# Output product by Strassen's scheme, with its weight sums formed in memory during the head loop

### What is the reference?

```python
def reference(x, mem, norm_g, w_in, ..., w_br_a, w_br_b, w_br_c, w_out, final_g):   # x: 1 x 512 x 2048, w_out: 2048 x 2048, all fp32
    u = rmsnorm(x, norm_g)
    proj = u @ w_in                                       # 2048 x (12 * 1024 + 16), split into ten parts, gates included
    p_a = (gated_deltanet(...) * silu(z_a)) @ w_br_a      # 8 heads, chunks along the sequence
    p_b = (s5_layer(...) * silu(z_b)) @ w_br_b
    p_c = (memory_cross_attention(...) * silu(z_c)) @ w_br_c
    merged = gates[0] * p_a + gates[1] * p_b + gates[2] * p_c      # 512 x 2048
    h = x + merged @ w_out
    return rmsnorm(h, final_g)
```

### What does the change do?

The output product uses Strassen's scheme in Winograd's form on halves of rows, inner dimension and columns: seven products instead of eight, each in units of one inner tile, 256 rows and 256 columns, so that a unit has 7 x 2 x 3 = 42 products of 256 columns and there are 4 x 8 units (1344 products). Products 2 and 3 of the last column group are taken at the very end (`last_row`). The sums of merged tiles are made by GpSimd (`merged_sums`). The sums of quarters of `w_out` are made in memory, in the tensor `weight_sums` (`forms_d`): 16 copies of 0.5 MB in the attention's loads and 16 more in the loads of rounds 4 to 7 (SyncE's queue), and 32 adding stores of 0.5 MB, four in each round (GpSimd's queue). The copies of a round wait for the adding stores of rounds before. The output product then loads seven pieces of 256 columns for each unit, four of them from `weight_sums`. GpSimd also adds the shared sums to the output rows and multiplies by the gains.

```diff
+        k.forms_d = nc.dram_tensor("weight_sums", [W, 4, W], F32, kind="Internal").ap()
...
+QC = 256
+GROUPS = D // (2 * QC)
+UNITS = GROUPS * KW
+ORDER = (1, 2, 3, 6, 7, 4, 5)
+FIRST = (3, 2, 6, 4, 5, 1, 7)
+SHARED = (1, 6, 7, 4, 5)
...
@@ sync_program
+    def copy_top_left(j, t, f):
+
+        rows = bass.ds(count(j, t * P, 2 * P), P)
+        sp.dma_start(k.forms_d[rows, f, :], k.w_out[rows, 0:W]).then_inc(k.sp_st, 16)
+
     def attention_loads(j):
         for b, (w, c0) in enumerate(((k.w_kv, 0), (k.w_kv, W), (k.w_in, QC0), (k.w_in, ZC0))):
             for t in range(2):
                 load_fm(k, sp, B_XA + 2 * b + t, 8, j, w, count(j, c0 + t * P, 2 * P))
+                if b > 1:
+                    copy_top_left(j, b - 2, (F_TOP, F_LEFT)[t])
...
+    def copy_sums(i, n):
+
+        if n == 0:
+            sp.wait_ge(k.sp_st, 16 * (2 * KW + 4 * (i - 4)))
+            sp.wait_ge(k.w_sums, 16 * 4 * (2, 4, 5, 6)[i - 4])
+        t = 4 * (i % 2) + n
+        new, old = (F_THREE, F_LEFT) if i < 6 else (F_ALL, F_THREE)
+        sp.dma_start(sums_of(k, t, new), sums_of(k, t, old)).then_inc(k.sp_st, 16)
+
     def mixer_loads(j, l=None):
         for b, c0 in enumerate(MIX_COLS):
+            if j[0] >= 4 and b in (1, 4, 5, 7):
+                copy_sums(j[0], (1, 4, 5, 7).index(b))
             if b == 2 and l:
                 decay_rows(l)
...
+    def output_weights(n):
+
+        g, t = divmod(n, KW)
+        s = n % 4
+        if n == 0:
+            sp.wait_ge(k.gb_st0, 8 * KW)
+            sp.wait_ge(k.gb_st1, 8 * KW)
+            sp.wait_ge(k.w_sums, 16 * 4 * HEADS)
...
+        sp.dma_start(k.wx[:, s, 0:1, :], quarters(k, t * P, g)[:, 1:2, :]).then_inc(k.w_in_half[s], 16)
...
+        sp.dma_start(k.wyr[s], k.forms_d[t * P:(t + 1) * P, :, g * QC:(g + 1) * QC]).then_inc(k.w_in_half[s], 16)
...
@@ pool_program
-    def mixer(j, l):
+    def mixer(j, l, r):
...
+        def add_weights(n):
+
+            if n == 0:
+                pool.wait_ge(k.sp_st, 16 * (2 * KW + 4 * max(r - 3, 0)))
+                wait(pool, k.w_sums, 16 * 4 * r)
+            t = 2 * r + n // 2 if r < 4 else 4 * (r % 2) + n
+            f = (F_TOP, F_LEFT)[n % 2] if r < 4 else F_THREE if r < 6 else F_ALL
+            top, left = (t + KW * (f in (F_LEFT, F_ALL))) * P, W * (f != F_LEFT)
+            pool.dma_start(sums_of(k, t, f), k.w_out[top:top + P, left:left + W], accum_op=ALU.add).then_inc(k.w_sums, 16)
+
...
-        if j: turn_back(0); arguments(2); turn_back(1); arguments(3); turn_back(2); turn_back(3)
+        if j:
+            add_weights(0)
+            turn_back(0)
+            arguments(2)
+            add_weights(1)
+            turn_back(1)
+            arguments(3)
+            add_weights(2)
+            turn_back(2)
+            turn_back(3)
+            add_weights(3)
...
     for i in range(2, HEADS):
-        mixer((i, -1), (i, -2))
+        mixer((i, -1), (i, -2), i - 1)
...
+    def merged_sums(i):
+
+        lo, hi, s = k.merged[:, i, :], k.merged[:, KW + i, :], k.sraw
+        tt = pool.tensor_tensor
+        tt(s[:, 0, i, :], lo[:, QC:S], hi[:, QC:S], ALU.subtract).then_inc(k.m_sum, 1)
...
@@ tensor_program
+    def product(n, p, last_x, last_y):
...
+        hi, lo = operand(p, t)
+        wh = k.wph[n % 2][:, PIECE[p], :]
+        wl = k.wxl[:, n % 4, PIECE[p], :] if PIECE[p] < 3 else k.wyl[n % 4][:, PIECE[p] - 3, :]
+        for i in range(2):
+            a, o = slice(i * P, (i + 1) * P), bank[:, i * QC:(i + 1) * QC]
+            mm = pe.matmul(o, hi[:, a], wh, start=t == 0 and i == 0, stop=False)
...
+            pe.matmul(o, hi[:, a], wl, start=False, stop=False)
+            mm = pe.matmul(o, lo[:, a], wh, start=False, stop=t == KW - 1 and i == 1)
...
+    for n in range(UNITS):
+        order = product_order(n)
...
+        for p in order:
+            product(n, p, last_x, last_y)
...
-    for c in range(4):
-        if c == 1:
-            pe.wait_ge(k.mrg, 2 * KD)
-        wait(pe, k.h_s, 4 * (c - 1))
-        for kb in range(4 if c < 3 else 2):
-            for half in range(2):
-                for m in range(NT):
-                    mm = output(c, kb, half, m)
```

More of the change, by code:

```diff
@@ L263, in build @@
         with ExitStack() as area:
[L264 to L268, removed]
+            with ExitStack() as a:
+                k.zv0 = sb(a, "zv0", [S])
+                k.zv1 = sb(a, "zv1", [S])
+                k.gg0 = sb(a, "gg0", [S])
+                k.gg1 = sb(a, "gg1", [S])
+            with ExitStack() as a:
+                k.wx = sb(a, "wx", [4, 3, QC])
+            k.wxl = sb(area, "wxl", [4, 3, QC], F32R)
+            with ExitStack() as a:
+                k.merged = sb(a, "merged", [KD, S])
+            k.hrow = sb(area, "hrow", [NT, D])
             with ExitStack() as b:
@@ L277, in build @@
                     k.yst = sb(a, "yst", [KW, S])
[L278 to L283, removed]
+            k.sxh = sb(area, "sxh", [3, KW, QC], F32R)
+            with ExitStack() as a:
+                k.sraw = sb(a, "sraw", [3, KW, QC])
+            k.sxl = sb(area, "sxl", [3, KW, QC], F32R)
+            k.fg = sb(area, "fg", [D])
+            k.ssq = sb(area, "ssq", [NT, 4])
         k.sp_waits, k.pe_waits, k.pool_waits, k.w_hi, k.w_lo = \
@@ L584, in sync_program @@
             for pair in range(2):
-                c = count((i, 0), 2 * pair * P, 4 * P)
+                c = count((i, 0), pair * W, 2 * P)
                 load_fm8(k, sp, B_BR + KW * n + pair, 2, (i, 0), k.branch_w[br], c, c + P)
-    with sp.Fori(0, 4) as i:
-        for kb in range(4):
-            load_tm(k, sp, B_OUT + kb, 4, (i, 0), k.w_out, 4 * kb, i * S)
-    for m in range(NT):
[L594 to L597, removed]
@@ new lines, in input_columns, with last_weights @@
+    def input_columns(g):
+        if g == 0:
+            sp.wait_ge(k.m_lo, operand_count("low", KW - 1))
+            sp.wait_ge(k.m_sum, 4 * KW)
+        wait(sp, k.xr_in, 64 * g)
+        for m in range(NT):
+            sp.dma_start(output_columns(k, [m], g), k.x[m * P:(m + 1) * P, :].rearrange("p (h c) -> p h c", h=2)[:, :, g * QC:(g + 1) * QC]).then_inc(k.xr_in, 16)
+    def last_weights(v):
+        sp.wait_ge(k.w_used, y_part(UNITS - 4 + v))
+        for i in range(2):
+            sp.dma_start(k.wyr[v][:, 2 * i:2 * i + 2, :], quarters(k, (KW + 4 + 2 * v + i) * P, GROUPS - 1)).then_inc(k.w_in_half[v], 16)
@@ new lines, in sync_program @@
+    for n in range(UNITS):
+        output_weights(n)
+        if n in (7, 9, 11, 13):
+            input_columns((n - 7) // 2)
+    for v in range(2):
+        last_weights(v)
+    for n, m in enumerate(TAIL_ROWS):
+        sp.wait_ge(k.x_scale, NT + n + 1)
+        sp.wait_ge(k.h_fg, 12 + 2 * n + 1)
+        sp.dma_start(k.out[m * P:(m + 1) * P, 0:W], k.hrow[:, m, 0:W]).then_inc(k.sp_st, 16)
+        sp.wait_ge(k.h_fg, 12 + 2 * n + 2)
+        sp.dma_start(k.out[m * P:(m + 1) * P, W:D], k.hrow[:, m, W:D]).then_inc(k.sp_st, 16)
@@ L606, with sums_of, output_columns, quarter @@
 BRANCHES = (0, 2, 1)
+F_TOP, F_THREE, F_ALL, F_LEFT = 0, 1, 2, 3
+def sums_of(k, t, f):
+    return k.forms_d[t * P:(t + 1) * P, f, :]
+TAIL_ROWS = (2, 3, 0, 1)
+def output_columns(k, rows, g):
+    v = k.hrow[:, rows[0], :] if len(rows) == 1 else k.hrow[:, rows[0]:rows[-1] + 1, :]
+    v = v.rearrange("p (h c) -> p h c" if len(rows) == 1 else "p m (h c) -> p m h c", h=2)
+    return v[:, :, g * QC:(g + 1) * QC] if len(rows) == 1 else v[:, :, :, g * QC:(g + 1) * QC]
+def quarter(k, rows, half, g):
+    a = half * W + g * QC
+    return k.hrow[:, 2 * rows:2 * rows + 2, a:a + QC]
+def halves(v):
+    return v.rearrange("p (i c) -> p i c", i=2)
 def pool_program(k, pool):
@@ L754, in pool_program, with row_gains, add_shared @@
     branch_load(1)
-    x_v = k.x.rearrange("(m p) c -> p m c", p=P)
+    def merged_sums(i):
+        lo, hi, s = k.merged[:, i, :], k.merged[:, KW + i, :], k.sraw
+        if i == 0:
+            pool.wait_ge(k.g_lo, 3 * KW)
+        tt = pool.tensor_tensor
+        tt(s[:, 0, i, :], lo[:, QC:S], hi[:, QC:S], ALU.subtract).then_inc(k.m_sum, 1)
+        pool.wait_ge(k.m_sum, 4 * i + 1)
+        tt(s[:, 1, i, :], s[:, 0, i, :], lo[:, 0:QC], ALU.subtract).then_inc(k.m_sum, 1)
+        tt(lo[:, QC:S], lo[:, 0:QC], lo[:, QC:S], ALU.subtract).then_inc(k.m_sum, 1)
+        pool.wait_ge(k.m_sum, 4 * i + 2)
+        tt(s[:, 2, i, :], hi[:, 0:QC], s[:, 1, i, :], ALU.add).then_inc(k.m_sum, 1)
+    def row_gains(g, m):
+        pool.wait_ge(k.h_sq, 4 * g + TAIL_ROWS.index(m) + 1)
+        o = output_columns(k, [m], g)
+        gain = k.fg[:, :].rearrange("p (h c) -> p h c", h=2)[:, :, g * QC:(g + 1) * QC]
+        pool.tensor_tensor(o, o, gain, ALU.mult).then_inc(k.h_fg, 1)
+    def add_shared(g, part):
+        last = g == GROUPS - 1
+        rows, half, v = ((0, 1, k.gk0), (1, 1, k.t3), (1, 0, k.t3), (0, 0, k.gk1))[part]
+        if part == 0:
+            pool.wait_ge(k.o_p1, g + 1)
+            pool.wait_ge(k.xr_in, 64 * (g + 1))
+        if last:
```

(278 more changed lines are left out.)

165 lines of the change are left out of this document (103 added, 62 removed).

### What does the profiler show before the change?

How to read it: one execution, slowest core, us unless ns; L and a number is a source line. 1 busy time by engine, 2 the same in 40 slices (tenths; PEclk the granted TensorE clock), 3 DMA queues, 4 the chain that set the end, 5 groups by cost and what they waited for, 6 DMA issues and landing times.

```text
span 2095.8 us, 30735 instructions
## 1 busy us (share of the span) xinstructions
PE 2067.8 (99%) x12124; PEld 1691.8 (81%) x12124; DVE 1267.3 (60%) x1779; ACT 804.7 (38%) x1055; POOL 744.7 (36%) x555
## 2 busy tenths in 40 slices
PE   7999999999999999999999999999999999999998
PEld 6799888888787787877878778777778888888886
DVE  6554353439688596885968959676433335454333
ACT  5433232353344533445334443453242222232223
POOL 0000000038576585765857658577201000100000
PEclk9999999999999999999999999999999999999999
DMA  8244343453343433434334343343356565553334
GB/s 258 61 127 135 102 134 91 114 135 91 104 116 94 121 97 104 115 95 120 97 104 114 96 117 100 104 117 102 103 169 207 173 184 150 180 151 110 112 123 149
DMA packets 382913, 260.63 MB, mean 124 GB/s; under 512 B 23769, under 2 KB 351810, under 8 KB 382146
## 3 DMA queue, kind: packets, MB, share of 16 engines
q1 hardware_dynamic: 364146, 203.16, 35.6%
q0 software_dynamic: 11408, 43.00, 5.9%
q10 hardware_dynamic: 7232, 12.72, 1.6%
HBM read 223.17 MB, written 27.28 MB: 119 GB/s over the span
## 4 chain that ended last, share of the span: by engine, by line
PE 94%; DVE 2%; DMA 1%; ACT 1%; issue 1%; POOLq 0%; ACTq 0%; DVEq 0%
PE bank L456 29%; PE bank L458 28%; PE bank L457 28%; PE bank L1097 1%; PE bank L979 1%; PE bank L991 1%; DMA yst<-s_out 1%; DVE wl L450 1%; PE bank L1046 0%; PE bank L1087 0%; PE bank L952 0%; PE bank L1035 0%; PE bank L1088 0%; PE bank L1077 0%; PE bank L1060 0%
## 5 line engine op out<-in xcount | busy, mean ns | idle before, releaser
L456 PE MATMUL bank<-uh,wh 128*128 128x512 f32 x2048 | 826.1, 403 | 2.9 <-DVE wl L450 2.7
L458 PE MATMUL bank<-uh,wl 128*128 128x512 f32 x2048 | 799.3, 390 | 0.0
L457 PE MATMUL bank<-ul,wh 128*128 128x512 f32 x2048 | 799.0, 390 | 0.0
L450 DVE TENSOR_TENSOR wl<-raw,wh 128x1024 fp32r<-128x1024 f32 x352 | 468.6, 1334 | 476.3 <-ACT wh L442 475.0
L442 ACT ACTIVATE wh<-raw 128x1024 fp32r<-128x1024 f32 x352 | 370.2, 1058 | 552.2 <-DMA raw<-in_w_in_dram 182.0
L456 PEld LDWEIGHTS bank<-uh,wh 128*128 128x128 f32 x2048 | 384.7, 188 | 90.5 <-issue 10.0
L458 PEld LDWEIGHTS bank<-uh,wl 128*128 128x128 f32 x2048 | 384.4, 188 | 83.5
L457 PEld LDWEIGHTS bank<-ul,wh 128*128 128x128 f32 x2048 | 385.2, 188 | 74.1 <-issue 1.9
L622 POOL DMA_DIRECT2D gated_c<-ox x8 | 4.3, 543 | 372.6 <-DVE ox L1808 371.9
L663 POOL TENSOR_TENSOR hr<-tcos,gr 128x512 f32<-128x512 f32 x32 | 51.7, 1615 | 199.4 <-DVE gi L2138 199.3
L1449 ACT ACTIVATE gk<-bank 128x512 f32<-128x512 f32 x48 | 28.7, 598 | 192.0 <-PE bank L458 192.0
(11 more groups left out here) (355 smaller groups left out, 2826.1 us busy)
## 6 DMA issues: line engine op xcount, KB each, us to landing
raw<-in_w_in_dram SPq DMA_DIRECT2D x224, 512.0 KB, 3.9
raw<-in_w_kv_mem_dram SPq DMA_DIRECT2D x32, 512.0 KB, 4.0
raw<-in_w_out_dram SPq DMA_DIRECT2D x32, 512.0 KB, 3.6
gates<-gk ACTq DMA_DIRECT2D x48, 256.0 KB, 4.3
gates<-gates POOLq DMA_DIRECT2D x24, 512.0 KB, 4.7
raw<-in_s_w_glu_dram SPq DMA_DIRECT2D x16, 512.0 KB, 4.0
raw<-in_w_br_c_dram SPq DMA_DIRECT2D x16, 512.0 KB, 3.9
raw<-in_w_br_a_dram SPq DMA_DIRECT2D x16, 512.0 KB, 4.0
```

The source lines that it names most:

```text
L450: dve.tensor_tensor(k.wl[slot][:, c], k.raw[slot][:, c], k.wh[slot][:, c].bitcast(F32), ALU.subtract).then_inc(k.w_lo, 1)
L456: pe.matmul(o, ah, bh, start=start, stop=False)
L457: pe.matmul(o, ah, bl, start=False, stop=False)
L458: return pe.matmul(o, al, bh, start=False, stop=stop)
```

### What were the times without the change?

| what | before |
|---|---|
| time, median of 3 runs (lowest to highest) | 2096.83 us (2096.33 to 2097.33) |
| profiled execution: its own time / its span | 2097.53 us / 2095.8 us |
| TensorE busy | 2067.8 us (99%) |
| VectorE, ScalarE, GpSimd busy | 60%, 38%, 36% |
| granted TensorE clock, mean | 0.998 |
| chain that ended last | PE 94%, DVE 2%, DMA 1%, ACT 1%, issue 1% |
| output product (1900 to 2076 us): DMA share, rate | 0.33, 112 GB/s |
| weights `raw<-in_w_in_dram`, 512 KB, issue to landing | 3.9 us (median of 224) |
| `gates<-gates` in GpSimd's queue, 512 KB, issue to landing | 4.7 us (median of 24) |

### What was predicted before the run?

TensorE, 99% busy and 94% of the chain, was taken to bound the kernel. 2096.8 - 15.8 (output product) + 2 (waits) + 27 (idle in three rounds) = 2110 us, range 2088 to 2130.

### Faster or slower?

The edit cost 1.4% of the run time.

| | before | after |
|---|---|---|
| time, median | 2096.58 us (4 runs) | 2126.40 us (4 runs) |
| ratio, 95% interval | | 1.0141 (1.0128 to 1.0153) |
| span of the profiled execution | 2095.8 us | 2125.2 us |
| last S5 sum of the head loop starts at | 1496.6 us | 1535.1 us |
| first product of the output stage starts at | 1913.8 us | 1954.0 us |

The kernel became 29.8 us slower, 1.4%. The table splits the 29.4 us between the spans: +38.5 us in the head loop and what lies ahead of it, 40.2 - 38.5 = +1.7 us up to the first output product, the output's products themselves 161.2 instead of 174.3 us (-13.1), and from the last product to the end 10.0 instead of 7.7 us (+2.3).

What follows compares the result with a forecast made beforehand.

Steps and rivals of the forecast that it cites:

- The main cause: Head loop, from round 5: copy ahead of block 1's load waits in SyncE's queue for all four adding stores; 27 us.
- The length of the wait: Rounds 5 to 7: store lands in 7 us, copy and load take 6.5; half there at 975.5, split about 978.
- some 9 us of idle TensorE, in rounds 5, 6 and 7, 27 us: Head loop: block 1's late half leaves TensorE idle some 9 us in each of three rounds, 27 us in all.
- the recurrent state behind VectorE's split: Head loop: the state at 968.5 us stands behind the late half's split in VectorE's order; TensorE reads it at once.
- The other copies and stores wait for nothing late: Copies and stores other than the copy ahead of block 1's load: no late wait, no term in the sum.
- The gain: Output product: 768 products, 174.1 us, become 1344, 158.3 us; 15.8 us less, with 2 us given back for waits.
- the allowance: Output product: 2 us given back for waits at the start and at the last group's late pieces.
- The way named to the other side: Adding store and copy quick as plain loads beside the weights' load: three waits about 3 us each, 2092 us; faster 0.20.

### Why was the prediction wrong in size and right in direction?

The forecast was 2110 us, slower; measured were 2126.4, against 2096.6 before: a loss of 29.8 us where 13.2 was forecast.

**The main cause was named rightly.** From round 5 on, the copy ahead of block 1's weights waits, in SyncE's queue, which carries the weights' loads, for all four adding stores of the round still running, and the fourth is issued only after GpSimd's last rotation of a round. In the first of three such rounds the half of block 1 is issued at 969.9 us; before the change it was issued at 955.2. TensorE runs out of work and stops, three times. That is the cause of the whole loss: with the first copy of a round issued ahead of block 4 instead of block 1, the others behind it, and nothing else changed the kernel took 2091.7 us, and with the fourth store moved ahead of the last rotation 2091.8 us, both 0.2% faster than the kernel before. The Trainium skill, DMA: Bandwidth & Descriptors, SWDGE vs HWDGE vs iDMA, ties accumulation during a DMA to GpSimd. All 32 adding stores of the trace are in GpSimd's queue; no run here tried another.

**The length of the wait was right.** The terms were 7 us for the store to land and 6.5 us for copy and load together, and some 9 us of idle TensorE. The trace has 5.9 to 7.0 us for the store, 5.7 to 6.5 us for the load beside the copy, and 8.1 to 8.5 us of idle. (The forecast had the half landed at 975.5 us; its own terms, 961.5 + 7 + 6.5, give 975.0. The trace has 976.4.)

**The step that failed: "some 9 us of idle TensorE, in rounds 5, 6 and 7, 27 us".** It priced the three stops at their idle time, 27 us; they cost 35.5. It took the idle time for the cost. A round became 11.9 us longer, because the stop has two followers. In the first joint TensorE's granted clock falls to 0.50 during the stop and is back 4.7 us after TensorE resumed, 2.3 us lost. And ScalarE and VectorE, which had stood as well, bring their held-up work together with the recurrence, so that TensorE stands another 1.25 us for the state behind the S5 work. The 35.5 us are the difference between the traces (the last S5 sum of the head loop starts at 1535.1 us; with the copies moved later at 1499.6).

**Who held TensorE.** The forecast said the recurrent state behind VectorE's split. The wait that ended last was one step earlier: ScalarE's copy of the new values, behind ScalarE's own split of the late half. The state would have come next: VectorE's split ended at 978.8 us and the state was copied at 979.05. In the written order of both engines the late half's split stands ahead of what the recurrence needs, so it held both.

**"The other copies and stores wait for nothing late" left out two costs, 4.7 us.** Even with the copies moved later the last S5 sum starts 3.0 us later than before the change; without any sums that delay is 0.1 us. A round without a stop is 131.5 us with adding stores, at 0.5 MB or at 32 KB each, and 131.1 us without them. The second cost lies behind the head loop: GpSimd's drain there is 5.6 us instead of 3.0 in every run with adding stores, full size or 64 columns wide (without them its idle time is 7.18 us, against 7.07 before the change), and ScalarE's next split waits for it. TensorE then stands for 2.5 to 2.6 us in each of these runs and in none without adding stores. Something else in this stretch became shorter, as the first output product starts 40.2 us late where the head loop had given 38.5, 1.7 more: without any sums the stretch from the last S5 sum to the first output product is 415.2 us, before the change 417.2, in the kernel after 418.9.

**The gain was too high by 3.0 us.** Forecast were 13.8 us: 174.1 us for 768 products at 0.2267 us against 158.3 us for 1344 at 0.1178, less 2 us for waits. The products took 161.2 instead of 174.3 us, 13.1 us less, so their pace and the allowance were nearly right. But the end of the kernel, which the forecast left as it was, grew from 7.7 to 10.0 us. The chain of waits shows why, and no run moved it: GpSimd adds the shared products to the rows, its last addition to the first rows ends at 2110.1 us, and the chain of sum, root, reciprocal and scaling of four rows starts only then. By the Trainium skill, TensorE: Matmul & The Clock Gate, Back-to-back issue gap, the gap after an isolated product at the full clock is its columns / 2.4 + 2.5 ns. The estimate from that is 109.2 ns at 256 columns and 215.8 at 512, and for 1344 against 768 products 19.0 us less. The traces have 117.8 and 226.7 ns and the stage 13.1 us less, so the measurement decides, and the smaller gain stands.

Sum of the misses: 8.5 (the three stops) + 3.0 (head loop) + 1.7 (up to the first output product) + 3.0 (output stage) = 16.2 us, and 2110.0 + 16.2 = 2126.2 us.

**The way named to the other side** was that store and copy are as quick as plain loads and each wait shrinks to 3 us. With transfers of a sixteenth the waits did shrink, to 3.0, 2.9 and 2.3 us, and still cost 15.4 us in the three rounds: where the clock stayed up and no second wait came a stop of 2.9 us made the round 3.3 us longer, and where both came 3.0 us made it 5.9 longer; the kernel took 2107.2 us and stayed 0.5% slower than before. So that way is not open while the order stays; moving either end of the wait is.

### What carries over to other kernels?

A queue that carries the critical loads should never wait for something that another engine issues at the end of its round: look for the time of issue of what is waited for, not for its size, and move either end until it has landed before the queue gets there. When TensorE has no slack, price a stop at its idle time plus the slow clock behind it plus the jam of the engines that stood with it; here 8.1 us of idle were 11.9 us of time, 3.0 us with both followers 5.9, and 2.9 us without them 3.3. An algebraic saving of an eighth in products was 13.1 of 174.3 us, since a product of half the columns takes 52% of the time, and the sums that it needs took 6.7 us back even with the stops gone, partly through a drain at the end of a phase that no byte count shows.

### What did the runs show of the hardware?

- After stops of 8.1 to 8.5 us the granted clock of TensorE was always 0.50, and back at 1.00 4 to 5 us after the first product. After stops of 2.3 to 3.0 us it went either way: with small transfers it fell to 0.50 after 3.0 and 2.3 us of standing and stayed at 1.00 after 2.9 us; at the end of the head loop, where TensorE stands for 2.5 to 2.6 us, it fell to 0.50 in two kernels (copies moved later, fourth store moved ahead) and stayed at 1.00 in two (the kernel after, the one with small transfers). With stops of 1.1 to 1.3 us it stayed at 1.00.
- An adding store of 0.5 MB from memory to memory landed in 7.1 us (median of 32), a plain copy of the same size in 5.1 to 5.5 us, a load of it in 4.0. With 32 KB, in as many rows of a sixteenth of the length, the same store took 3.6 us and the copy 3.4 to 3.6: half of the store's time or more is there at a sixteenth of the bytes.
- GpSimd's drain at the end of the head loop took 5.6 us with adding stores in its queue and 3.0 before the change, whatever the stores' size, long after the last of them had landed. What it waits for stays open.
- 46 MB more of traffic, up to 138 against 106 GB/s in a round, cost no measurable time in rounds without a stop: they were 131.5 us with stores and copies of 0.5 MB and of 32 KB alike, and 131.1 us without them.
